# Gated-linear-attention scans on one core: the key multiplication of the next level in front of the weight split and the masked score copies

## The chip, the cores and the metric

The kernel runs on one core of a Trainium2 chip (TensorE, VectorE, ScalarE, GpSimd and SyncE, which issues most of the transfers). The metric is the device time of one execution in microseconds (us); less is better. Rows of the trace call the engines PE (matmuls), PEld (TensorE's weight loads), DVE (VectorE), ACT (ScalarE), POOL (GpSimd) and SP (SyncE).

## The reference

The input is one sequence of 512 tokens of width 1024, in float32. A first block (dilated attention, a gated delta net, a feed-forward) is followed by two layers of a second block. Each of these layers has a mixer sublayer with three mixers "a", "b", "c", and a feed-forward sublayer. Mixers a and c, and b with fixed decays, are bidirectional gated linear attention, four heads each:

```python
def bidirectional_scan(q, k_fwd, k_bwd, v, log_g_fwd, log_g_bwd):
    fwd = chunked_gated_linear_attention(q, k_fwd, v, log_g_fwd, True)
    bwd = flip(chunked_gated_linear_attention(flip(q), flip(k_bwd), flip(v), flip(log_g_bwd), False))
    return fwd + bwd
```

For a pair of tokens i and j the score is the sum over the channels of q[i] k[j] times the product of all gates between j and i. Head width is 128 in a and 64 in c. The mixers' outputs are normalised per head, gated, projected, merged and added to the residual.

## The kernel before, in words

**Weights and matmuls.** All products with weights run in split form: each float32 weight tile is rounded by ScalarE into a high part WH (line 1046, the rounding), VectorE subtracts it from the original into a low part WL (line 1659, the weight split), and TensorE makes three products per tile (lines 2400 and 2481). A job is a product with one weight tile of up to 128 x 2048 in two buffers; the split of the next job's weights is done while this job's matmuls run. Weight tiles are loaded by SyncE into three raw buffers.

**Scans.** In each of the two layers there are four scans of mixer a (one head of width 128 each) and two of mixer c (two heads of width 64 each), 12 in all. A scan covers the sequence by a binary tree: level 0 is the diagonal, and at level x, from 1 to 8, blocks of b = 2^(x-1) tokens exchange scores with their siblings. Before each level the keys KK and queries QQ are multiplied in place by the gates of that level, so that they carry the decay up to the border between siblings. Level 9 and what follows put scores, values and far states together.

**Who does what at a level.** TensorE runs the score matmuls of level x (line 2835 for levels 1 to 7, line 2844 for level 8) from a copy KS of the keys as weights and QQ as moving data, and then some parts of weight jobs (`fill`). ScalarE copies the keys into KS (`lane_keys`, line 1478), once the keys of the level before are done and TensorE is through with the old KS. VectorE multiplies the keys (line 2156) and the queries (line 2159), splits the next job's weights where the plan puts it (`fill`, from line 1895, calling `split`), evacuates finished jobs (lines 1845 and 1865), and copies the level's scores from PSUM into the score tile under the mask of that level (line 2168, once in a, twice in c). GpSimd makes the product of queries and first gates and the tree of gate products (lines 888 and 895).

**The order.** Each engine runs its instructions in the order of the program. The plan of which job's parts stand in which level is a list made before (`FILLED`, `parts`); `fill(st, slot)` issues an engine's share of it. On VectorE a scan before the change has this order at level x: the keys (waiting for the gates `lanes`, for the queries of the level before by `decayed`, and for KS by `k_lane`; at level 8 for TensorE's level 8 by `levels`), the queries (waiting for TensorE's level x), `fill` of slot x - 1, and the masked copy of level x (waiting for the masked copy before). In the scans 1 to 3 of mixer a, the previous head is finished beside the scan: behind level 1's masked copy VectorE multiplies it by its norm (line 2185), ScalarE rounds it (line 1512, the high part), and behind level 2's masked copy VectorE makes its low part (line 2190). On ScalarE the order is: copy of the keys of level 1, score copy of level 0, the head's root, `fill` of slot 0, then at each step the copy of the keys of the next level, at the first of them the head's high part, and `fill`.

TensorE's waits for level x + 1 are for `k_lane` (the copy KS of that level), `decayed` (the queries of level x) and `scores_put` (the masked copy of level x - 1, whose bank it writes).

Of the kernel before, what the change touches and what calls it, by code (L numbers as in the profile page):

```python
# [379 lines left out]
def program(nc, wstream, x_in, params_in, relb_in, walpha_in, wlow_in, cond_in, const_in, out):  # L380
    ctx = ExitStack()
    with ctx:
# [195 lines left out]
        def bc(ap, *dims):  # L578

            return bass.AP(ap.tensor, ap.offset, [list(ap.ap[0])] + [list(d) for d in dims])  # L580
# [5 lines left out]
        def lanes(t, b):  # L586

            return bc(t[:, :, :], [2 * b, S // (2 * b)], [S + b, 2], [1, b])
# [26 lines left out]
        def lane_gates(g1, gt, b, keys):  # L615

            n = S // b
            g = g1[:, :, :] if b == 1 else gt[:, :]
            at = 0 if b == 1 else tree_at(b)
            off, step = (n + 1, -(n + 1)) if keys else (1, n - 1)  # L620
            return bass.AP(g.tensor, g.offset + at + off, [list(g.ap[0]), [2, n // 2], [step, 2], [0, b]])
# [130 lines left out]
        def parts(st, slot):  # L752

            every, slots = FILLED[st], SLOTS[st[1]]
            spread = len(every) - (PARTS // 2 if st[1] == "a" and st[3] == 3 else 0)
            if slot == slots:
                return every[spread:]
            if slot < 0 or slot > slots:
                return []
            return every[spread * slot // slots:spread * (slot + 1) // slots]  # L760

        def ended(st, slot):

            late = {slot - 1: ("abg",)} if st[1] == "a" else {slot - 1: None}
            if st[1] == "a":
                late[slot - 2] = ("aqf", "av", "ga")
                if slot == SLOTS["a"]:
                    late[slot - 1] = late[slot] = None
            return [n for sl in sorted(late) for n, part in parts(st, sl)
                    if part == PARTS - 1 and (late[sl] is None or STEPS[n][1] in late[sl])]  # L770
# [877 lines left out]
        def _(dve):  # L1648
            TT, TS, STT = dve.tensor_tensor, dve.tensor_scalar, dve.scalar_tensor_tensor

            def split(wi, half=None):

                j = PRODUCTS[wi]
                if wi == 0:
                    dve.wait_ge(s["w_rounded"], half + 1)
                elif half != 1:
                    dve.wait_ge(s["w_rounded"], wi + 2)
                now = slice(j.size // 2 if half == 1 else 0, j.size // 2 if half == 0 else j.size)
                TT(WL[:, wi % 2, now], raw[:, j.load % RAW, now], WH[:, wi % 2, now].bitcast(F32), ALU.subtract  # L1659
                   ).then_inc(s["w_split"], 2 if half is None else 1)  # L1660
# [207 lines left out]
            def forget(layer, h):  # L1868

                a, done = aslot[h % 2], 3 * (forgets(("mix", "a", layer, h)) - 1)  # L1870
                lo, om = (t[:, layer - 1, h:h + 1] for t in (lbound, rest))
                dve.wait_ge(s["act_evac"], evacuated("abg", layer, h))
                dve.wait_ge(s["lb_dve"], 10)
                TS(a["G1"][:, :, :], a["G1"][:, :, :], om, lo, ALU.mult, ALU.add).then_inc(s["prep"], 1)
                TS(a["KK"][:, :, :], a["KK"][:, :, :], om, None, ALU.mult).then_inc(s["prep"], 1)
                dve.wait_ge(s["prep"], done + 1)
                TS(a["G1"][:, :, :], a["G1"][:, :, :], TINY, None, ALU.max).then_inc(s["prep"], 1)
# [8 lines left out]
            def end(n):  # L1886

                j = JOBS[n]
                _, kind, layer, i = STEPS[n]
                if j.last and kind in ("wout", "down", "up", "pa", "pb", "pc"):  # L1890
                    evacuate(n, j, kind, layer, i)
                if kind == "bv" and i == 1:
                    centered(layer, 1)

            def fill(st, slot):

                for n, part in parts(st, slot):
                    if part in (0, 2):
                        split(JOBS[n].w + 1, part // 2)
                for n in ended(st, slot):  # L1900
                    end(n)

                for n, part in parts(st, slot - 2):
                    if part == PARTS - 1 and STEPS[n][1] == "abg":
                        forget(STEPS[n][2], STEPS[n][3])
# [236 lines left out]
            def scan(st, u, hd, QQ, KK, g1, gt, hs):  # L2142

                sc0 = 7 * scan_before[st]
                for level in range(1, 9):
                    b = 2 ** (level - 1)
                    dve.wait_ge(s["lanes"], 8 * u + level)
                    if level == 1:
                        dve.wait_ge(s["levels"], 10 * u + 1)
                    if level > 1:  # L2150
                        dve.wait_ge(s["decayed"], 16 * u + 2 * (level - 1))
                    if level < 8:
                        dve.wait_ge(s["k_lane"], 7 * u + level)
                    else:
                        dve.wait_ge(s["levels"], 10 * u + level + 1)
                    TT(lanes(KK, b), lanes(KK, b), lane_gates(g1, gt, b, True), ALU.mult
                       ).then_inc(s["decayed"], 1)
                    dve.wait_ge(s["levels"], 10 * u + level + 1)
                    TT(lanes(QQ, b), lanes(QQ, b), lane_gates(g1, gt, b, False), ALU.mult
                       ).then_inc(s["decayed"], 1)  # L2160
                    fill(st, level - 1)
                    if level < 8:
                        for x, (e, ST) in enumerate(hs):
                            if level == 1:
                                dve.wait_ge(s["scores_copied"], copies_before[st] + x + 1)
                            else:
                                dve.wait_ge(s["scores_put"], sc0 + len(hs) * (level - 2) + x + 1)
                            dve.copy_predicated(bc(ST[:, :, :], [640, 4], [1, P]),
                                                bc(masks[:, level - 1, :], [0, 4], [1, P]),
                                                bank[4 + 2 * e + level % 2][:, :].rearrange("p (j t) -> p j t", j=4)  # L2170
                                                ).then_inc(s["scores_put"], 1)
                    if st[1] == "a" and st[3] > 0 and level == 1:
                        head_scaled(st, hd - 1)
                    if st[1] == "a" and st[3] > 0 and level == 2:
                        head_low(st, hd - 1, st[3] - 1)
                fill(st, 8)
                fill(st, 9)
                fill(st, 10)

            def head_scaled(st, hd):  # L2180

                sq, rr, tt = TEMPS[st[1]][0]
                dve.wait_ge(s["h_r"], hd + 1)
                dve.wait_ge(s["h_t"], hd + 1)
                TT(tt, tt, rr, ALU.mult).then_inc(s["h_y"], 1)

            def head_low(st, hd, y):

                dve.wait_ge(s["h_high"], hd + 1)
                TT(YL[:, y, :], TEMPS[st[1]][0][2], YH[:, y, :].bitcast(F32), ALU.subtract).then_inc(s["h_low"], 1)  # L2190
# [34 lines left out]
            for n, st in enumerate(STEPS):  # L2225
# [97 lines left out]
                elif st[0] == "mix":  # L2323
# [45 lines left out]
                    if kind == "c":  # L2369
                        scan(st, u, hd, cQQ, cKK, cG1, cGT, [(0, cST[0]), (1, cST[1])])  # L2370
                        finish(st, [(x, 2 * i + x, cg[:, x, :]) for x in range(2)], hd, layer)
                    else:
                        a = aslot[i % 2]
                        scan(st, u, hd, a["QQ"], a["KK"], a["G1"], a["GT"], [(i % 2, a["ST"])])
                        finish(st, [(i % 2, i, agate[:, i, :])], hd, layer)
                        fill(st, 11)
# [758 lines left out]
```

## Time and profile before

| | |
|---|---|
| time, median of three runs | 2751.9 us (2751.0, 2751.9, 2760.12) |
| the profiled execution | 2759.72 us, its span 2757.8 us |
| TensorE matmuls busy | 2688.0 us, 97% of the span |
| VectorE busy | 1446.7 us, 52% |
| ScalarE busy | 1124.3 us, 41% |
| GpSimd busy | 229.8 us, 8% |
| chain that ended last | TensorE 92%, VectorE 3%, ScalarE 2% |
| key multiplications, line 2156 | 96 instructions |
| masked copies, line 2168 | 112 instructions |

Busy times are sums over the whole span. In a timeline each row has the start and the length in us; a bracket at its end gives the idle time of the engine before it and what ended it. The end of an instruction is start plus length; the next one on the same engine may start a little before that.

### The profile page before, as it was taken

The page shows a single profiled execution, that of the slowest core. Times are in us where ns is not written, and L with a number is a line of the kernel's source. Part 1 is how long each engine was busy: PE and PEld are TensorE (multiplying, and loading weights), DVE is VectorE, ACT ScalarE, POOL GpSimd, SP SyncE. Part 2 cuts the span into 40 slices and gives each one's busy share as a digit, 9 for nine tenths or more (in the row PEclk, how much of TensorE's full clock was granted, in tenths as well). Part 3 has the DMA queues.
Part 4 walks back from the last instruction along what each step waited for, and adds up shares of the span by engine and source line. Part 5 has one row for each costly group of instructions (what it writes and reads, how often), then busy time and mean ns, then how long its engine had stood idle before and what let it go on. Part 6 is the DMA issues. An engine that isn't in the chain of part 4 may idle for free.

```text
span 2757.8 us, 39552 instructions
## 1 busy us (share of the span) xinstructions
PE 2688.0 (97%) x16938; PEld 2187.9 (79%) x16938; DVE 1446.7 (52%) x1871; ACT 1124.3 (41%) x1381; POOL 229.8 (8%) x205
## 2 busy tenths in 40 slices
PE   7999899999999999999999999999999999999998
PEld 5876867888887878777788888887787777888886
DVE  7586657443466665455564444556554455633322
ACT  4475344222244543455442222355425464422221
POOL 0012310000012110001010001010100010100000
PEclk9999999999999999999999999999999999999999
DMA  7530024433332124322343434321241212232221
GB/s 278 199 147 31 4 71 161 159 138 134 125 123 92 58 109 152 124 79 85 113 155 138 151 135 145 119 92 69 81 168 67 76 70 94 83 107 92 90 97 58
DMA packets 46293, 307.99 MB, mean 112 GB/s; under 512 B 5535, under 2 KB 6047, under 8 KB 12584
## 3 DMA queue, kind: packets, MB, share of 16 engines
q1 hardware_dynamic: 44136, 296.62, 29.4%
q0 software_dynamic: 1984, 8.85, 1.1%
q8 instruction: 134, 2.20, 0.3%
q14 instruction: 39, 0.32, 0.0%
HBM read 301.24 MB, written 2.12 MB: 110 GB/s over the span
## 4 chain that ended last, share of the span: by engine, by line
PE 92%; DVE 3%; ACT 2%; issue 1%; DMA 1%; POOL 1%; SPq 0%; DVEq 0%; ACTq 0%; POOLq 0%
PE bank L2481 71%; PE bank L2400 6%; PE bank L2620 2%; PE bank L2835 2%; PE bank L2460 2%; PE bank L2866 1%; PE bank L2891 1%; DVE WL L1659 1%; DMA raw<-in_wstream_dram 1%; PE bank L2548 1%; PE bank L3034 1%; DMA xT<-in_x_dram 0%; POOL eadd L918 0%; ACT WH L1046 0%; PE bank L2844 0%
## 5 line engine op out<-in xcount | busy, mean ns | idle before, releaser
L2481 PE MATMUL bank<-HH,WH 128*128 128x512 f32 x2192 | 875.0, 399 | 4.3 <-DVE WL L1659 2.4
L2481 PE MATMUL bank<-HH,WL 128*128 128x512 f32 x2192 | 854.8, 390 | 0.0
L2481 PE MATMUL bank<-HL,WH 128*128 128x512 f32 x2192 | 854.3, 390 | 0.0
L1659 DVE TENSOR_TENSOR WL<-raw,WH 128x2048 fp32r<-128x2048 f32 (+3 forms) x264 | 486.1, 1847 | 550.8 <-ACT WH L1046 550.6
L1046 ACT ACTIVATE WH<-raw 128x2048 fp32r<-128x2048 f32 (+2 forms) x221 | 395.2, 1788 | 338.0 <-PE bank L2481 312.9
L2481 PEld LDWEIGHTS bank<-HH,WH 128*128 128x128 f32 x2192 | 411.7, 188 | 102.8 <-issue 7.7
L2481 PEld LDWEIGHTS bank<-HH,WL 128*128 128x128 f32 x2192 | 411.5, 188 | 87.3
L2481 PEld LDWEIGHTS bank<-HL,WH 128*128 128x128 f32 x2192 | 411.9, 188 | 85.4 <-issue 4.1
L2481 PE MATMUL bank<-AH,WH 128*128 128x512 f32 x492 | 191.4, 389 | 0.0
L2481 PE MATMUL bank<-AL,WH 128*128 128x512 f32 x492 | 191.4, 389 | 0.0
L2481 PE MATMUL bank<-AH,WL 128*128 128x512 f32 x492 | 191.4, 389 | 0.0
L1702 DVE CUSTOM_DVE_ANT_0 raw<-raw,ctab 128x1024 f32<-128x1024 f32 x140 | 169.4, 1249 | 9.8 <-ACT ctab L1053 5.1
L1275 ACT ACTIVATE AH<-SG 128x512 fp32r<-128x512 f32 x66 | 40.6, 633 | 264.4 <-DVE SG L1841 264.4
L2400 PE MATMUL bank<-WH,HH 128*128 128x256 f32 x448 | 130.3, 291 | 1.2 <-DVE WL L1659 1.2
L1841 DVE TENSOR_TENSOR SG<-SG,bank 128x512 f32<-128x512 f32 x66 | 42.4, 683 | 167.6 <-PE bank L2481 166.4
L2400 PE MATMUL bank<-WL,HH 128*128 128x256 f32 x448 | 127.1, 284 | 0.0
L2400 PE MATMUL bank<-WH,HL 128*128 128x256 f32 x448 | 127.0, 284 | 0.0
L1151 ACT ACTIVATE SG<-bank 128x512 f32<-128x512 f32 x60 | 32.6, 596 | 211.6 <-PE bank L2481 211.6
L2481 PEld LDWEIGHTS bank<-AH,WL 128*128 128x128 f32 x492 | 92.3, 188 | 19.3
L2481 PEld LDWEIGHTS bank<-AL,WH 128*128 128x128 f32 x492 | 92.3, 188 | 19.1
L2481 PEld LDWEIGHTS bank<-AH,WH 128*128 128x128 f32 x492 | 92.3, 188 | 19.1
L906 POOL TENSOR_TENSOR nadd<-nsq 128x512 f32<-128x512 f32 x6 | 12.6, 2094 | 1079.1 <-ACT nsq L1104 794.2
(436 smaller groups left out, 3480.5 us busy)
## 6 DMA issues: line engine op xcount, KB each, us to landing
raw<-in_wstream_dram SPq DMA_DIRECT2D x254, 1024.0 KB, 4.8
raw<-in_wstream_dram SPq DMA_DIRECT2D x24, 512.0 KB, 3.3
raw<-in_wstream_dram SPq DMA_DIRECT2D x12, 768.0 KB, 4.3
bgamma<-in_consts_dram POOLq DMA_DIRECT2D x2, 1288.0 KB, 6.1
xT<-in_x_dram SPq DMA_DIRECT2D x2, 1024.0 KB, 11.3
raw_early<-in_wstream_dram SPq DMA_DIRECT2D x1, 2048.0 KB, 10.0
bturn<-bqk POOLq DMA_DIRECT2D x8, 256.0 KB, 4.4
out_dram<-ost SPq DMA_DIRECT2D x4, 512.0 KB, 2.7
```

What stands on the lines that cost most here:

```text
L1046: A(WH[:, wi % 2, now], raw[:, j.load % RAW, now], ACT.Copy).then_inc(s["w_rounded"], 1)
L1151: A(dst, src, f, scale=scale).then_inc(s["act_evac"], 1)
L1275: A(AH[:, 2 * i + m, :], SG[:, m, :], ACT.Copy).then_inc(s["f_high"], 1)
L1659: TT(WL[:, wi % 2, now], raw[:, j.load % RAW, now], WH[:, wi % 2, now].bitcast(F32), ALU.subtract).then_inc(s["w_split"], 2 if half is Non ...
L1702: dve.tensor_tensor_reduce(src, src, ctab[:, :], 1.0, 0.0, ALU.mult, ALU.add, mod[:, layer, g, k:k + 1]).then_inc(s["ada_mac"], 1)
L1841: TT(SG[:, m, :], SG[:, m, :], o[m][:, :], ALU.mult).then_inc(s["dve_evac"], 1)
L2400: i = MM(o, a, b, start=first and n == 0, stop=last and n == total - 1)
L2460: last = MM(o[m][:, :], a, b, start=j.first and u == 0 and q == 0, stop=u == j.units - 1 and q == 2)
L2481: last = MM(o[m][:, :], a, b, start=j.first and u == 0 and q == 0, stop=j.last and u == j.units - 1 and q == 2)
L2548: MM(bank[4][:, :], ones[:, :], nsq[:, k % 2, :], start=k == 0, stop=k == KD - 1).then_inc(s["n_sum"], 1)
L2620: last = MM(dst[hp, chunk(n)], lhs[hp, chunk(n)], rhs(hp, chunk(n)), start=True, stop=True)
L2835: last = MM(o[keys, out_c], KS[pr, P * j + 64 * x:P * j + 64 * x + 64], qs, start=True, stop=True)
```

## The change

VectorE's part of `scan` makes the keys of the next level directly behind the queries of this level, in front of `fill` and the masked copy. Levels 1 and 8 keep their keys at the start of the level. The counts of the semaphores stay as they are, since keys and queries still alternate.

```diff
                 sc0 = 7 * scan_before[st]
-                for level in range(1, 9):
+
+                def faded_keys(level):
+
                     b = 2 ** (level - 1)
                     dve.wait_ge(s["lanes"], 8 * u + level)
...
                         dve.wait_ge(s["levels"], 10 * u + level + 1)
                     TT(lanes(KK, b), lanes(KK, b), lane_gates(g1, gt, b, True), ALU.mult
                        ).then_inc(s["decayed"], 1)
+
+                faded_keys(1)
+                for level in range(1, 9):
+                    b = 2 ** (level - 1)
+                    if level == 8:
+                        faded_keys(8)
                     dve.wait_ge(s["levels"], 10 * u + level + 1)
                     TT(lanes(QQ, b), lanes(QQ, b), lane_gates(g1, gt, b, False), ALU.mult
                        ).then_inc(s["decayed"], 1)
+                    if level < 7:
+                        faded_keys(level + 1)
                     fill(st, level - 1)
```

## Rows read from the trace of the kernel before

**Rows 1.** The page, busy time of each engine.
```profile
PE 2688.0 (97%) x16938; PEld 2187.9 (79%) x16938; DVE 1446.7 (52%) x1871; ACT 1124.3 (41%) x1381; POOL 229.8 (8%) x205
```

**Rows 2.** Groups by line, weight loads of line 2835: busy, mean, idle before.
```profile
L2835 PEld LDWEIGHTS bank<-a_QQ,a_KS 128*64 128x64 f32 x896 | 32.0, 137 | 20.6 <-issue 17.3 <-ACT a_KS L1478 2.0 <-POOL a_QQ L888 0.7
L2835 PEld LDWEIGHTS bank<-cQQ,cKS 64*64 64x64 f32 x896 | 16.3, 134 | 13.3 <-issue 7.1 <-ACT cKS L1478 6.2
```

**Rows 3.** Timeline of VectorE, third mixer, layer 1, first scan.
```profile
1213.90 1.18 DVE L2159 TENSOR_TENSOR cQQ<-cQQ,cG 128x512 f32<-128x512 f32 x1
1215.49 1.22 DVE L1659 TENSOR_TENSOR WL<-raw,WH 128x1024 fp32r<-128x1024 f32 x1 [0.40 <-ACT WH L1046]
1216.63 1.34 DVE L2168 COPY_PREDICATED cST<-masks,bank 128x512 f32<-128x512 uint8 x2
1217.86 0.67 DVE L2156 TENSOR_TENSOR cKK<-cKK,cGT 128x512 f32<-128x512 f32 x1
1218.46 0.68 DVE L2159 TENSOR_TENSOR cQQ<-cQQ,cGT 128x512 f32<-128x512 f32 x1
...
1222.03 0.68 DVE L2159 TENSOR_TENSOR cQQ<-cQQ,cGT 128x512 f32<-128x512 f32 x1
...
1228.53 0.69 DVE L2159 TENSOR_TENSOR cQQ<-cQQ,cGT 128x512 f32<-128x512 f32 x1 [0.95 <-PE bank L2835]
...
1236.53 0.67 DVE L2159 TENSOR_TENSOR cQQ<-cQQ,cGT 128x512 f32<-128x512 f32 x1
```

**Rows 4.** Timeline of ScalarE, the same scan.
```profile
1213.52 1.94 ACT L1046 ACTIVATE WH<-raw 128x2048 fp32r<-128x2048 f32 x1
1215.32 0.71 ACT L1478 ACTIVATE cKS<-cKK 128x512 f32<-128x512 f32 x1
1218.57 0.63 ACT L1478 ACTIVATE cKS<-cKK 128x512 f32<-128x512 f32 x1 [2.54 <-DVE cKK L2156]
```

**Rows 5.** Timeline of TensorE, the same scan: level 3, then the next job.
```profile
1219.26 0.69 PE L2835 MATMUL bank<-cQQ,cKS 64*64 64x64 f32 x32 [0.88 <-ACT cKS L1478]
...
1221.38 0.39 PE L2481 MATMUL bank<-HH,WH 128*128 128x512 f32 x1
```

**Rows 6.** VectorE's line 2298, a chain: one line's durations (ns), three in the timeline.
```profile
L2298 DVE SCALAR_TENSOR_TENSOR CO<-cvb,params,CO x36: 750/752/2425, 122.9 to 188.3; 128x512 f32<-128x512 f32 x36
...
176.54 2.32 DVE L2298 SCALAR_TENSOR_TENSOR CO<-cvb,params,CO 128x512 f32<-128x512 f32 x3
```

**Rows 7.** Timeline of TensorE, third mixer, layer 2, first scan, level 3.
```profile
2194.88 0.69 PE L2835 MATMUL bank<-cQQ,cKS 64*64 64x64 f32 x32 [0.88 <-ACT cKS L1478]
```

**Rows 8.** Timeline of VectorE and ScalarE, third mixer, layer 1, second scan.
```profile
1283.73 1.18 DVE L2159 TENSOR_TENSOR cQQ<-cQQ,cG 128x512 f32<-128x512 f32 x1 [1.06 <-PE bank L2835]
...
1283.98 0.73 ACT L1478 ACTIVATE cKS<-cKK 128x512 f32<-128x512 f32 x1
```

**Rows 9.** Timeline of VectorE, first mixer, layer 1, second scan.
```profile
882.08 1.17 DVE L2159 TENSOR_TENSOR a_QQ<-a_QQ,a_G 128x512 f32<-128x512 f32 x1 [2.47 <-PE bank L2835]
883.08 0.75 DVE L2168 COPY_PREDICATED a_ST<-masks,bank 128x512 f32<-128x512 uint8 x1
...
885.68 0.69 DVE L2159 TENSOR_TENSOR a_QQ<-a_QQ,a_GT 128x512 f32<-128x512 f32 x1 [0.68 <-PE bank L2835]
...
889.86 0.68 DVE L2159 TENSOR_TENSOR a_QQ<-a_QQ,a_GT 128x512 f32<-128x512 f32 x1
```

**Rows 10.** Timeline of ScalarE, the same scan.
```profile
884.43 0.63 ACT L1512 ACTIVATE YH<-ttt 128x512 fp32r<-128x512 f32 x1 [1.59 <-DVE ttt L2185]
...
886.78 0.62 ACT L1478 ACTIVATE a_KS<-a_KK 128x512 f32<-128x512 f32 x1
```

**Rows 11.** Timeline of TensorE, the same scan, level 4.
```profile
892.07 0.69 PE L2835 MATMUL bank<-a_QQ,a_KS 128*64 128x64 f32 x16
```

**Rows 12.** TensorE's pause behind the third mixer's scan, and the granted clock (PEclk) after it.
```profile
1251.12 1.12 PE L2891 MATMUL bank<-sqt,ones 128*128 128x512 f32 x2 [2.19 <-ACT sqt L1491]
...
1252.30:1255.50 3.20, 3.20 (x11) 2.17 (x11) 0.31 (x1) 3.16 (x5) 0.00 (x0) 0.50 0.00 0
```

## The prediction, made before the changed kernel was run

> **What bounds the kernel now.** I read the page first, then the list of instruction groups by line, then the per-engine timelines of four of the scans, in order of time. The page says that TensorE is busy for 97% of the span [rows 1], so the change can pay only where TensorE stands still for something that VectorE's order of work delays. The list shows where that is: the score matmuls of line 2835 (levels 1 to 7) waited with their weight loads 6.2 us for the copied keys in the third mixer and 2.0 us in the first, over all twelve scans; the rest of their idle time is "issue" [rows 2]. Everything that this edit could remove is therefore at most 8.2 us, 0.30% of the time. About 0.3% is also what a measurement of this kernel can tell from no change.
>
> Names from here on: Lx is TensorE's score matmul of level x, kx and qx are VectorE's multiplications of keys and queries at level x, KSx is ScalarE's copy of the keys that Lx loads as weights. By the code, Lx+1 needs qx, KSx+1 and the masked copy of level x-1; KSx+1 needs kx and the end of Lx; qx needs the end of Lx; kx+1 needs KSx+1 and the end of qx.
>
> **What the change moves.** Nothing is added or removed: no instruction, no transfer, no queue other than VectorE's. In each of 12 scans, six key multiplications (k2 to k7) move in front of the weight split, the other evacuations and the masked copies of the level before. Before: q1, split, copies, k2, q2. After: q1, k2, split, copies, q2. The work between two q's is the same. Two things change: kx+1 ends earlier, and it can no longer use the split and the copies as cover for its two waits. Those waits are the edit's price, and behind each stand the split, the copies and q of the next level.
>
> **What an earlier key could give.** The only large stalls are L2 and L3 of the third mixer's first scan in each layer. L3 started at 1219.26 after 0.88 us of idling, released by KS3 [rows 5], which ended at 1218.57 + 0.63 = 1219.20 [rows 4]. But q2 ended at 1218.46 + 0.68 = 1219.14 [rows 3], and L3 needs it too. An earlier key alone gains 0.06 us there. L2's stall comes from KS2, which stood on ScalarE behind a 1.94 us weight rounding [rows 4], not behind VectorE.
>
> **What the waits cost there.** q1 ended at 1213.90 + 1.18 = 1215.08 [rows 3]; KS2 ended at 1215.32 + 0.71 = 1216.03 [rows 4]. Before, VectorE used this gap for the split, from 1215.49, as soon as the rounding was done. Now k2 stands first and the split behind it waits for KS2. From a ScalarE end to its waiter the trace shows 0.03 us (rounding 1215.46, split 1215.49 [rows 3, 4]) and 0.06 us (KS3 1219.20, L3 1219.26). I take 0.05, with 0.03 and twice 0.06 as bounds. So k2 starts at 1216.08; to the next start it takes 0.60, the split 1.14, the two copies 1.23 (differences of starts in rows 3); q2 starts at 1219.05 instead of 1218.46 and ends at 1219.73. **L3 is 0.53 us later.**
>
> A second price is new on every level: k now follows q directly and waits for its end. Independent instructions of this kind overlap by 0.08 us (0.68 long, 0.60 from start to start [rows 3]). A chain in which each waits for the one before shows none: three instructions of 0.75 us (a median over that line) take 2.32 us, 0.785 from start to start [rows 6]. That is 0.03 us behind the end, so 0.11 us more for each k. The VectorE page of the Trainium skill ("VectorE: DVE Perf Modes", section "The DRAIN you can't avoid") reports that chained instructions with a semaphore each took no longer than without, so this price would be nothing by it, and the sum below about 0.5 us smaller. Rows 6 say otherwise, and I go by them.
>
> With it, q3 starts at 1219.05 + 0.71 + 0.60 + 1.14 + 1.23 = 1222.73 against 1222.03 before (k3 behind q2, then split and copies), so L4 is some 0.64 us late. The second split, now behind k3, runs from 1220.36 to 1221.58; TensorE's next job, which reads it and began at 1221.38, has itself moved to 1221.9 [rows 5], so 0.3 us of cover is left, and beyond that L4 would wait for q3 anyway. The transfers that SyncE starts once a split is done fill a buffer of three in turn, which is read three loads later; some 1 us there is covered by the jobs between. At q5 VectorE had 0.95 us of idle time before [rows 3], which takes up its own lag, and TensorE's 0.64 remains. From there k6 (which waits for q5, and for KS6, which starts together with q5) and k7 put 0.14 and 0.11 us on top, since a long evacuation leaves VectorE no idle time until q7. q7, at 1236.53 before [rows 3], comes 0.89 us later, and L8, which needs it, moves by the same. Behind L8 all of the scan's end hangs on TensorE's own progress, so nothing is given back: 0.9 us. The same scan of the second layer has the same stall to the hundredth (0.88 [rows 7]): **1.8 us together.** Bounds: without the 0.11 and with the shortest latency 0.6 each, with 0.12 at each of some five hand-overs 1.3 each, so 1.2 to 2.6 for the two.
>
> **What is covered.** In the other third-mixer scan KS2 ended at 1283.98 + 0.73 = 1284.71, before q1's end at 1283.73 + 1.18 = 1284.91 [rows 8]: nothing there. In the first scan of the first mixer ScalarE is in time but for KS7, which stands behind the evacuation of a job; k7, the split and q7 then slip into idle time, and TensorE's job parts of level 7 hide it: nothing. In the other six scans of the first mixer a previous head is normalised beside the scan, and there the cover is thin. In the one shown, k2 would start 0.03 us behind q1's end (882.08 + 1.17), at 883.28, and the masked copy 0.60 later, at 883.88 instead of 883.08 [rows 9]. The head's multiplication behind it is 0.8 us late, and with it on ScalarE the head's high part, begun at 884.43, the weight rounding behind it and KS3, which ended at 886.78 + 0.62 = 887.40 [rows 10]: now 888.2. So k3, put behind q2 (ending at 886.37 [rows 9]), waits 1.9 us for KS3, to 888.25; the split, the copy and the head's low part follow. Its old place was behind them. With 0.60 for k3, 1.14 for the split and 0.60 for each of the two others (as in rows 3), q3 starts at 891.2 and ends at 891.9, against 889.86 and 890.55 before. L4 began at 892.07 [rows 11], so some 0.1 us of cover is left out of 1.5. The other five scans are alike. I take nothing for the six; with 0.12 instead of 0.03 to 0.05 at the four hand-overs on the way they would cost up to 0.2 each, which lifts the upper bound to 3.8.
>
> **The sum.** The profiled execution took 2759.72 us (its span of 2757.8 and 1.9 around it); with 1.8 it would be 2761.5. It is itself 7.8 us above the median shown and agrees with the slowest of the three runs (2760.12); against the median, 2751.9 + 1.8 = **2753.7**.
>
> **Rivals.** (1) *No cost at all*: the waits fall into idle time that I overlooked, or L8's lag is given back. Time 2751.9. For it: VectorE idles at q5. Against: L3 stands directly behind q2.
>
> (2) *The keys are what L3 waits for.* The trace names KS3 as L3's releaser, and if q2 did not slip, the 0.88 us of both layers would go: 2750.1. At most the whole 8.2 us of rows 2 would go: 2743.7. The Perfetto Trace Analysis page of the Trainium skill (section "Optimization Strategy") advises to find what releases a gap and make that dependency start sooner, which would recommend this edit; rows 3 and 5 show a second dependency 0.06 us behind the first. Against it: q2's start is worked out as later, not equal.
>
> (3) *The clock.* In the first layer's scan TensorE stood still for 2.19 us until 1251.12, and in the 3.2 us from 1252.3 the granted clock was 0.50, the lower level of 1.2 GHz [rows 12]. Half speed over 3.2 us is worth 1.6 us. If L3's longer pause (1.4 us) brings such a drop in each layer: 2751.9 + 1.8 + 3.2 = 2756.9. Against: the drop is seen behind a longer pause. "TensorE: Matmul & The Clock Gate" of the Trainium skill (section "HAM oscillation") warns that idle gaps of TensorE bring the lower clock, and rows 12 agree.
>
> (4) *Slower: six first-mixer scans lose their cover.* Place: L4. It decides once q3 is more than 0.1 us later than I work out, say because KS3 comes out one ScalarE operation further back than in my order. Price: such an operation, a 1.94 us rounding [rows 4], less the 0.1, in each of six scans: 11.0 us, with the third mixer's 1.8 a time of 2764.7. For it: VectorE's stand at k3 is sure, and 1.4 of 1.5 us of cover goes. Against: ScalarE's order is written out and I followed it; VectorE idles before later q's and takes a lag up there.
>
> That the change doesn't do what it says is excluded by its text: the order of one engine's instructions is what the program says.
>
> **How the numbers follow.** Forecast 0.60, (1) 0.12, (2) 0.06, (3) 0.12, (4) 0.10. Only (4) lies beyond 0.3% (8.3 us) by itself, and the largest form of (2) nearly reaches it. The three runs shown spread by 9.1 us, so a median of three may by itself land at 2760; that adds 0.01 to slower, and 0.05 on the other side stand for it and for (2). Faster 0.05, same 0.84, slower 0.11. The range takes in (1), (3), the bounds (up to 2755.7) and most of the run spread: 2748 to 2761. Beyond lie most of (4) and the top of (2).
>
> **What would show it.** Right: in the first scan of the third mixer k2 directly behind q1 but idle some 1 us for KS2; L3 later, released by q2 with an idle time near 1.4 us; every k 0.7 us behind its q; in the first mixer k3 waiting for KS3, with L4 on time. Wrong: k2 without a wait; L3 nearer to L2 than before; TensorE idle before L4 of the first mixer's later scans; a lower granted clock around L3.

## The result, and the profile after

| | before | changed | ratio (95%) |
|---|---|---|---|
| first measurement, 20 runs each | 2753.98 us | 2761.09 us (2757.71 to 2765.86) | 1.0023 (1.0016 to 1.0029) |
| second, 35 and 12 runs | 2755.82 us | 2759.17 us | 1.0015 (1.0005 to 1.0025) |
| third, 23 and 12 runs | 2756.44 us | 2758.40 us | 1.0012 (1.0002 to 1.0023) |

The ratio comes with each result; it is not the quotient of the two medians beside it, which lie 7.1, 3.4 and 2.0 us apart. The changed kernel is slower by 0.12 to 0.23%, by these ratios 3.3 to 6.3 us (the expectations below say 6.2 for the first and 4.1 for the second), which is inside the 0.3% taken as no change. The forecast was 2753.7 us, 1.8 us over before, with a range of 2748 to 2761: the first measurement lies 7.4 us above the forecast, at the very end of the range (0.09 us past it). The sign and the place of the 1.8 us were right; they were too small. How much of the first measurement's 6 us belongs to the change is the main question below.

The page of the changed kernel, its line of busy times (of before: [rows 1]):

```profile
PE 2684.0 (97%) x16938; PEld 2186.1 (79%) x16938; DVE 1453.3 (53%) x1871; ACT 1124.2 (41%) x1381; POOL 224.5 (8%) x205
```

The instructions are those of before, the busy shares agree within one point, and the profiled execution took 2759.35 us with a span of 2757.5. The one shown of before took 2759.72: **two single executions can't be compared by their spans here**, since those of one kernel spread over some 12 us (before in the second measurement: 2750.17 to 2762.49). What can be compared is a stretch with a common start. All times below are therefore counted from the start of a scan's L1. For that the starts in before are needed. The timeline of all engines there: L1 of the first mixer's scan of [rows 9 to 11], then KS1, k1, L1, L4 and L8 of the third mixer's scan of [rows 3 to 5].

```profile
881.15 0.88 PE L2835 MATMUL bank<-a_QQ,a_KS 128*64 128x64 f32 x16
...
1211.80 0.87 ACT L1478 ACTIVATE cKS<-cKK 128x512 f32<-128x512 f32 x1
...
1212.81 1.14 DVE L2156 TENSOR_TENSOR cKK<-cKK,cG 128x512 f32<-128x512 f32 x1 [8.72 <-ACT cKS L1478]
1212.94 0.89 PE L2835 MATMUL bank<-cQQ,cKS 64*64 64x64 f32 x32
...
1222.83 0.69 PE L2835 MATMUL bank<-cQQ,cKS 64*64 64x64 f32 x32
...
1237.26 1.16 PE L2844 MATMUL bank<-cQQ,cKK 64*128 64x128 f32 x16
```

The third mixer's first scan in the changed kernel, timeline of TensorE, levels 1, 3, 4 and 8, and then L1 and L3 of the same scan in layer 2 (lines behind the scan's code are 10 higher: 2835 is now 2845):

```profile
1208.32 0.89 PE L2845 MATMUL bank<-cQQ,cKS 64*64 64x64 f32 x32
...
1215.27 0.69 PE L2845 MATMUL bank<-cQQ,cKS 64*64 64x64 f32 x32 [1.51 <-DVE cQQ L2167]
...
1219.03 0.69 PE L2845 MATMUL bank<-cQQ,cKS 64*64 64x64 f32 x32
...
1233.87 1.16 PE L2854 MATMUL bank<-cQQ,cKK 64*128 64x128 f32 x16 [0.29 <-DVE cQQ L2167]
...
2185.33 0.89 PE L2845 MATMUL bank<-cQQ,cKS 64*64 64x64 f32 x32
...
2192.28 0.69 PE L2845 MATMUL bank<-cQQ,cKS 64*64 64x64 f32 x32 [1.51 <-DVE cQQ L2167]
```

L1 stands at 1212.94 before and 1208.32 now, so 4.62 is added to compare. L3 comes 1215.27 + 4.62 = 1219.89, against 1219.26 [rows 5]: 0.63 us late. Its idle time grew from 0.88 to 1.51, and the releaser is now the queries (q2) instead of KS3, as forecast. L4 comes 1219.03 + 4.62 = 1223.65, 0.82 us late, and L8 1233.87 + 4.62 = 1238.49, 1.23 us late; L8 has an idle time that it did not have. Layer 2 repeats it, with the same 6.95 us from L1 to L3 (1215.27 - 1208.32 and 2192.28 - 2185.33).

Timeline of VectorE in the same scan (keys are line 2158, queries 2167, masked copies 2178, the split 1659):

```profile
1209.28 1.18 DVE L2167 TENSOR_TENSOR cQQ<-cQQ,cG 128x512 f32<-128x512 f32 x1
1211.53 0.69 DVE L2158 TENSOR_TENSOR cKK<-cKK,cGT 128x512 f32<-128x512 f32 x1 [1.07 <-ACT cKS L1478]
1212.14 1.22 DVE L1659 TENSOR_TENSOR WL<-raw,WH 128x1024 fp32r<-128x1024 f32 x1
1213.27 1.32 DVE L2178 COPY_PREDICATED cST<-masks,bank 128x512 f32<-128x512 uint8 x2
1214.49 0.68 DVE L2167 TENSOR_TENSOR cQQ<-cQQ,cGT 128x512 f32<-128x512 f32 x1
1215.26 0.69 DVE L2158 TENSOR_TENSOR cKK<-cKK,cGT 128x512 f32<-128x512 f32 x1
...
1218.25 0.68 DVE L2167 TENSOR_TENSOR cQQ<-cQQ,cGT 128x512 f32<-128x512 f32 x1
...
1224.72 0.69 DVE L2167 TENSOR_TENSOR cQQ<-cQQ,cGT 128x512 f32<-128x512 f32 x1 [0.18 <-PE bank L2845]
1225.55 0.69 DVE L2158 TENSOR_TENSOR cKK<-cKK,cGT 128x512 f32<-128x512 f32 x1
...
1230.52 0.67 DVE L2167 TENSOR_TENSOR cQQ<-cQQ,cGT 128x512 f32<-128x512 f32 x1
1231.29 0.69 DVE L2158 TENSOR_TENSOR cKK<-cKK,cGT 128x512 f32<-128x512 f32 x1
...
1233.14 0.67 DVE L2167 TENSOR_TENSOR cQQ<-cQQ,cGT 128x512 f32<-128x512 f32 x1
```

And of ScalarE, KS2 and KS6:

```profile
1210.70 0.70 ACT L1478 ACTIVATE cKS<-cKK 128x512 f32<-128x512 f32 x1
...
1224.78 0.64 ACT L1478 ACTIVATE cKS<-cKK 128x512 f32<-128x512 f32 x1 [4.31 <-PE bank L2845]
```

This is the whole mechanism in rows. k2 stands directly behind q1 and idles 1.07 us for KS2; the split and the copies, which used that gap before [rows 3], queue behind it. q2 is at 1214.49 + 4.62 = 1219.11 instead of 1218.46. Idle before q5, 0.95 before, is 0.18 now: VectorE's lag is taken up there, TensorE's is not. In the list of groups the weight loads of line 2845 wait less for KS in the third mixer, and the rest of their idle time is put down to "issue" (of before: [rows 2]):

```profile
L2845 PEld LDWEIGHTS bank<-cQQ,cKS 64*64 64x64 f32 x896 | 16.4, 134 | 15.1 <-issue 12.9 <-ACT cKS L1478 2.2
```

Of the 6.2 us of waiting for copied keys 2.2 are left, so the edit did what it says, and yet the idle time rose from 13.3 to 15.1. The matmuls of that line name the queries: they idled 3.1 us before, all of it for KS, and 4.8 us now, 3.0 of it for QQ and 1.3 for KS.

In the first mixer, the scan of [rows 9 to 11] in the changed kernel, timeline of all engines (L1, KS3, k3, q3, L4):

```profile
873.62 0.88 PE L2845 MATMUL bank<-a_QQ,a_KS 128*64 128x64 f32 x16
...
880.09 0.61 ACT L1478 ACTIVATE a_KS<-a_KK 128x512 f32<-128x512 f32 x1
...
880.84 0.69 DVE L2158 TENSOR_TENSOR a_KK<-a_KK,a_GT 128x512 f32<-128x512 f32 x1 [1.99 <-ACT a_KS L1478]
...
883.80 0.68 DVE L2167 TENSOR_TENSOR a_QQ<-a_QQ,a_GT 128x512 f32<-128x512 f32 x1
...
884.58 0.69 PE L2845 MATMUL bank<-a_QQ,a_KS 128*64 128x64 f32 x16
```

k3 idles 1.99 us for KS3 (1.9 was worked out), and L4 comes 884.58 - 873.62 = 10.96 us behind L1, against 892.07 - 881.15 = 10.92 [rows 11]: 0.04 us late. The cover of 0.1 us was real, and it is just used up.

### The profile page after: what moved, and what is told of

It reads as the page before. It is cut to its first block and busy times, and to the rows that moved or that the text cites. A ratio compares the mean times of both kernels' runs of the same rounds, so it can differ in the third digit from the quotient of the medians.

```text
span 2757.5 us, 39552 instructions
## 1 busy us (share of the span) xinstructions
PE 2684.0 (97%) x16938; PEld 2186.1 (79%) x16938; DVE 1453.3 (53%) x1871; ACT 1124.2 (41%) x1381; POOL 224.5 (8%) x205
## 5 line engine op out<-in xcount | busy, mean ns | idle before, releaser
L1702 DVE CUSTOM_DVE_ANT_0 raw<-raw,ctab 128x1024 f32<-128x1024 f32 x140 | 169.5, 1250 | 9.3 <-ACT ctab L1053 5.1
```

Of the source, the lines that this page charges most:

```text
L1702: dve.tensor_tensor_reduce(src, src, ctab[:, :], 1.0, 0.0, ALU.mult, ALU.add, mod[:, layer, g, k:k + 1]).then_inc(s["ada_mac"], 1)
```

## The experiments

Four theories stand against each other. **A**: the price is the order on VectorE in the third mixer's first scan of each layer. **B**: it is in the first mixer's six later scans. **C**: TensorE's granted clock drops more often. **D** (formed after the first four runs): some of it belongs to the rewritten program, not to the order. All variants are made from one text, in which a function `early(level)` says which keys stand ahead:

```diff
+                    if level == 8 or level > 1 and not early(level):
+                        faded_keys(level)
                     dve.wait_ge(s["levels"], 10 * u + level + 1)
                     TT(lanes(QQ, b), lanes(QQ, b), lane_gates(g1, gt, b, False), ALU.mult
                        ).then_inc(s["decayed"], 1)
+                    if level < 7 and early(level + 1):
+                        faded_keys(level + 1)
```

Each row of this table is one kernel: what it moves, in microseconds from L1 against before, in the third mixer's first scan of layer 1 (layer 2 agrees within 0.06), where "end" is the first matmul behind the scan (line 2891 of before, [rows 12]); then the ratio to before; then the difference from the before runs beside it at equal granted clock. The last comes from a straight line through the 204 runs of the experiments' three sessions, with one slope for all, 2.2 us per 0.001 of clock; its standard error is 0.5.

| kernel | L3 | L4 | L8 | end | ratio (95%) | at equal clock |
|---|---|---|---|---|---|---|
| e0, before again | 0.00 | 0.00 | 0.00 | +0.02 | 1.0004 (0.9993 to 1.0014) | +0.9 |
| e1, third mixer only | +0.63 | +0.81 | +1.22 | +1.23 | 1.0009 (1.0000 to 1.0017) | +4.1 |
| e2, first mixer only | 0.00 | 0.00 | 0.00 | +0.01 | 0.9992 (0.9983 to 1.0001) | +1.0 |
| e3, all but the third mixer's k2 | 0.00 | +0.27 | +0.70 | +0.71 | 1.0009 (1.0000 to 1.0018) | +3.3 |
| f1, order of before, new text | -0.01 | 0.00 | 0.00 | 0.00 | 0.9998 (0.9988 to 1.0007) | -0.8 |
| f2, changed kernel again | +0.63 | +0.80 | +1.23 | +1.23 | 1.0015 (1.0005 to 1.0025) | +2.5 |
| f3, split behind q2 | -0.95 | -0.48 | -0.46 | -0.46 | 1.0010 (1.0000 to 1.0019) | -1.5 |
| f4, the third mixer's k2 only | +0.63 | +0.63 | +0.64 | +0.63 | 1.0009 (1.0000 to 1.0019) | +0.9 |
| g1, split behind q2 again | -0.95 | -0.44 | -0.44 | -0.42 | 0.9991 (0.9981 to 1.0002) | -2.4 |
| g2, changed kernel a third time | +0.63 | +0.80 | +1.24 | +1.27 | 1.0012 (1.0002 to 1.0023) | +2.3 |

e0 and f1 should read zero in the last column and read +0.9 and -0.8. That is how far a column of times can be trusted here, while the columns of the trace repeat to some hundredths.

**e0, before again.** No edit.

> The kernel before, run as a kernel of its own, as a control: ratio 1.000, and a second trace of it. Theory A (the measured 6 us are the third mixer's first scans, some 1.2 us each in the trace of the changed kernel, and otherwise clock drops and transfers that come and go from run to run): the mean granted clock of its runs scatters as in the changed kernel, between 0.993 and 0.996, and level 3 of the third mixer's first scans again stalls for 0.88 us. Theory C (the drops come with the change's longer pauses): its runs lie at 0.995 and above, clearly higher than those of the changed kernel.

Measured 2754.59 us against 2756.00 for the before runs beside it, every score matmul in its place: two traces of one kernel agree within 0.02 us inside the scans.

**e1, third mixer only**, and **e2, first mixer only**.

```diff
+                    return level < 8 and st[1] == "c"
```

```diff
+                    return level < 8 and st[1] == "a"
```

> Early keys in the third mixer's four scans alone, the first mixer's eight scans in the order of before. Theory A: the whole cost stays, 3 to 6 us (ratio 1.001 to 1.0022), with level 3 stalling 1.5 us in the first scan of each layer and 1.2 us lost per such scan up to level 8. Theory B (the first mixer's six later scans carry most of it): under 2 us.

> Early keys in the first mixer's eight scans alone, the third mixer's in the order of before. Theory A: no more than 0.3 us in the trace from level 1 to level 8 of all eight scans together, ratio 1.000. Theory B: 3 us or more (ratio above 1.001), seen as a shift of level 4 in the later scans.

Measured 2758.52 and 2756.91 us. In the trace the third mixer alone has all of the full change's shifts; the first mixer alone has 0.03 to 0.06 us at L4 of each of its six later scans, about 0.25 together, and nothing else inside the scans. e2's ratio is below 1, and at equal clock it stands where e0 does. B falls. e1's median is 2.5 us over the before runs beside it, under the 3 to 6 expected, though its shifts in the trace came as expected.

**e3, all but the third mixer's k2**, and **f4, k2 only**.

```diff
+                    return 2 < level < 8 or level == 2 and st[1] == "a"
```

```diff
+                    return level == 2 and st[1] == "c"
```

> As the changed kernel, but in the third mixer the keys of level 2 alone go back behind split and masked copies; the others stay early. If the wait for the copied keys of level 2 is the cost: level 3 stalls 0.9 us again, some 0.4 us are left per first scan (keys chained behind queries from level 3 on), 0.8 us in both layers, ratio 1.0003. If the chaining of each key behind its queries is the larger part: over 0.8 us left per such scan. If the clock follows level 3's pause, the clock of its runs is that of the kernel before.

> The kernel of before; only the keys of level 2 in the third mixer's scans stand directly behind the queries of level 1, so that VectorE waits there for KS2 with the split and the copies behind it. Theory A with parts that add up: 1.23 us (all keys early) less 0.71 (all but k2) is 0.52 us per first scan: L3 0.6 us late as in the full change, and 0.5 to 0.6 us at the end; 1.0 to 1.2 us over before, ratio 1.0004. Rival (VectorE's idle time at q5 gives it back): L3 0.6 us late, the end 0.2 or less. Rival (the chaining of later keys does nothing of its own): the end 1.2 us late as in the full change.

Measured 2758.61 us for e3 (before beside it 2756.00) and 2758.17 for f4 (2755.82): the times don't tell them apart from the full change. The trace splits the 1.23 us in two. The timeline of TensorE in e3, L1, L4 and L8:

```profile
1207.05 0.89 PE L2849 MATMUL bank<-cQQ,cKS 64*64 64x64 f32 x32
...
1217.21 0.69 PE L2849 MATMUL bank<-cQQ,cKS 64*64 64x64 f32 x32 [0.18 <-issue]
...
1232.07 1.16 PE L2858 MATMUL bank<-cQQ,cKK 64*128 64x128 f32 x16 [0.29 <-DVE cQQ L2171]
```

and in f4, L1, L3 and L8:

```profile
1208.37 0.89 PE L2849 MATMUL bank<-cQQ,cKS 64*64 64x64 f32 x32
...
1215.31 0.70 PE L2849 MATMUL bank<-cQQ,cKS 64*64 64x64 f32 x32 [1.50 <-DVE cQQ L2171]
...
1233.33 1.16 PE L2858 MATMUL bank<-cQQ,cKK 64*128 64x128 f32 x16
```

In f4 the wait for KS2 delays L3 by 0.63 us, and L8 is as late, no more and no less: nothing is given back at q5. In e3, with k2 at its old place, L3 is on time, and the other keys alone cost 0.70 at L8, twice what the forecast's terms give for them (0.11 + 0.14 + 0.11 = 0.36) and between the 0.4 and the 0.8 that its expectation set apart. Not all of that is the chaining of k behind q, since in e3 k3 waits for KS3 too. Timeline of VectorE in e3, q2 and k3:

```profile
1212.57 0.68 DVE L2171 TENSOR_TENSOR cQQ<-cQQ,cGT 128x512 f32<-128x512 f32 x1
1213.44 0.69 DVE L2162 TENSOR_TENSOR cKK<-cKK,cGT 128x512 f32<-128x512 f32 x1 [0.19 <-ACT cKS L1478]
```

Here k3 starts 0.87 us behind q2's start, in the full change 0.77 (1215.26 - 1214.49). These 0.10 us are nearly all of the 0.11 by which the two parts, 1.34 together, exceed the 1.23 of both, and by which f4's 0.63 exceeds the 0.52 that its expectation got by subtraction.

**f1, order of before in the new text**, and **f2, changed kernel again** (no edit).

```diff
+                    return False
```

> The text of the changed kernel (keys in a function of their own), but every key multiplication at the start of its level: VectorE's order is that of before. Theory A (the price is the order of VectorE in the third mixer's first scans, and nothing else is systematic): ratio 1.000, time within 1 us of before, every score matmul 0.00 us from its place in before. Theory D (part of the 6 us belongs to the rewritten program, as the late weight transfer near 1020 us, 8.3 us from issue to landing in the changed kernel and 6.9 us before, suggests: it stands ahead of every scan that the third-mixer-only kernel alters): the transfer takes over 8 us here too, TensorE waits 2.2 us instead of 0.7 behind it, and the time is 1.5 to 3 us over before.

> The changed kernel once more. Theory A: the scans of the third mixer end 1.23 us late again, each layer's first one, and the six later scans of the first mixer together 0.2 us, 2.7 us in all; the time is 2.7 us over before (ratio 1.001). Theory D: 4 to 6 us over before (ratio 1.0015 to 1.0022), with the transfer near 1020 us again over 8 us. If the transfer takes 6.9 us this time and the ratio is still above 1.0015, the late transfer is not the rest.

Measured 2754.04 and 2759.17 us. f1 is the kernel of before in time and, with one exception, in trace: L2 of the first mixer's fourth scans comes 0.3 us sooner behind L1, as it does in some scans of the changed kernel. So the rewritten text costs nothing by itself; D in that form falls. f2 repeats every shift of the first trace inside the third mixer's scans. By its ratio, 4.1 us, and with the transfer over 8 us again, it came out as D expected, so D's observation stands: the late transfer is real. TensorE's wait behind it, in f1 and in e1, whose order up to there is the same on every engine:

```profile
1024.20 0.50 PE L2495 MATMUL bank<-HH,WH 128*128 128x512 f32 x1 [0.70 <-DVE WL L1659]
```

```profile
1023.50 0.50 PE L2495 MATMUL bank<-HH,WH 128*128 128x512 f32 x1 [2.17 <-DVE WL L1659]
```

The wait is 0.70 to 0.73 us in four traces (before, e0, f1, f4), 1.63 in e3, and 2.08 to 2.33 in the other seven, among them f3 and g1, which don't touch the first mixer's order. So it is not the order of the scans that decides. But the loss is not small, and it is not given back. The first matmul behind the first mixer's fourth scan, ahead of the transfer, in before and then in the changed kernel:

```profile
1000.07 1.02 PE L2891 MATMUL bank<-sqt,ones 128*128 128x512 f32 x2
```

```profile
992.46 1.02 PE L2901 MATMUL bank<-sqt,ones 128*128 128x512 f32 x2
```

From there to L1 of the third mixer it takes 1212.94 - 1000.07 = 212.87 us before and 1208.32 - 992.46 = 215.86 in the changed kernel, 2.99 more. It is 212.83 or 212.84 in e0, f1 and f4, 213.73 in e3, 214.18 in f2, and 215.79 to 216.00 in the other six (e1, e2, f3, g1, g2 and the changed kernel). In those six 1.4 to 1.6 us is the longer wait itself. The rest goes with the granted clock, which falls behind the wait in these six traces, and not in the six others. The 3.2 us from the wait's end in the changed kernel (the clock is the third number from the end; f1 has 14 matmuls at 1.00 there):

```profile
1023.18:1026.38 3.20, 3.20 (x9) 2.58 (x10) 3.17 (x7) 0.00 (x0) 0.00 (x0) 0.62 0.00 0
```

With the scans' 2.7 us, worked out below, the changed kernel's trace is thus 5.7 us behind that of before in these stretches, the size of the first measurement's difference. That every execution of a kernel has this loss is not shown, since each kernel left one trace, and one kernel speaks against it: f3 and g1 would stand some 2 us over before with it, and they measured 1.9 over and 3.5 under. The traces also show something beside the lateness. A packet of 16 KB on queue q8 (its kind in the trace is "instruction") starts 24.34 to 24.63 us behind the matmul shown (1000.07 in before) in the four traces with the short wait, and 23.56 to 23.99 us in the eight others; the transfer, issued 18.0 us behind that matmul, lands at 24.87 to 24.93 and at 25.80 to 26.50. An earlier packet that holds up the rest of the transfer would explain the lateness. No run moved the packet alone, so that is argued and not shown.

**f3, split behind q2**, tried as the version that the working points to: the opposite move, with q2 ahead.

```diff
-                    fill(st, level - 1)
+                    if not (st[1] == "c" and st[3] == 0 and level == 1):
+                        if st[1] == "c" and st[3] == 0 and level == 2:
+                            fill(st, 0)
+                        fill(st, level - 1)
```

> The kernel of before; only in the first scan of the third mixer in each layer, the weight split of slot 0 stands behind the queries of level 2 instead of in front of the masked copies of level 1. Theory A (VectorE works without a pause from the split to the queries of level 4, and there this sum of work, not one key, sets the pace): L3 starts 0.8 us earlier, but L4 only by the 0.4 us that VectorE idled for the rounding in front of the split, and the end of the scan by as much: 0.4 us per scan, 0.8 us off the time, ratio 0.9997. Rival (a stall removed at L3 is kept): 0.85 us per scan, 1.7 us off the time. Rival (the next job needs the split sooner): the job behind L3 waits, and nothing is gained or the scan ends later.

Timeline of VectorE in f3: q1, the copies, k2, q2, and both splits behind it.

```profile
1211.33 1.18 DVE L2159 TENSOR_TENSOR cQQ<-cQQ,cG 128x512 f32<-128x512 f32 x1
1212.35 1.36 DVE L2171 COPY_PREDICATED cST<-masks,bank 128x512 f32<-128x512 uint8 x2
1213.60 0.67 DVE L2156 TENSOR_TENSOR cKK<-cKK,cGT 128x512 f32<-128x512 f32 x1
1214.27 0.69 DVE L2159 TENSOR_TENSOR cQQ<-cQQ,cGT 128x512 f32<-128x512 f32 x1
1214.88 2.35 DVE L1659 TENSOR_TENSOR WL<-raw,WH 128x1024 fp32r<-128x1024 f32 x2
```

Timeline of TensorE in f3, L1, L3 and L4:

```profile
1210.37 0.89 PE L2838 MATMUL bank<-cQQ,cKS 64*64 64x64 f32 x32
...
1215.74 0.70 PE L2838 MATMUL bank<-cQQ,cKS 64*64 64x64 f32 x32
...
1219.78 0.69 PE L2838 MATMUL bank<-cQQ,cKS 64*64 64x64 f32 x32 [0.41 <-ACT cKS L1478]
```

L3 has no idle time left and comes 5.37 us behind L1, 0.95 sooner than before (1219.26 - 1212.94 = 6.32). At L4 half of that is gone in a new wait of 0.41: VectorE works without a pause up to there, and the same sum of work ends only about as much sooner as the idle time ahead of the split, 0.40 [rows 3], was saved. This is theory A's expectation for the trace; the rival that the stall's gain is kept fails, and the next job does not wait for its split.

**g1, f3 once more**, and **g2, the changed kernel a third time**. f3's median of 2757.72 us contradicts its trace, so both were run again.

> The kernel with the split behind the queries of level 2 once more. In its trace the two first scans of the third mixer ended 0.48 us earlier each, yet its median lay 1.9 us above before, at a mean granted clock of 0.9938 over its runs against 0.9950 for before. Theory A (the clock's drops fall by chance, the order is worth what the trace shows): the mean clock comes back to 0.995 and the median lies 1 us under before, within 1.5 us. Rival (this order itself brings more clock drops): a mean clock of 0.994 again and a median 1 to 3 us over before. In both the scans end 0.48 us early in the trace.

> The changed kernel a third time, for the size of its difference: 6.2 us between the medians the first time, 4.1 the second; the scans in the trace account for 2.7. Theory A (2.7 us is all that belongs to the order): compared at equal granted clock, run by run, 2.7 us over before, within 1.2; the difference of the medians 2 to 5 us. Rival (something else of some 3 us comes with the order every time): 5 to 6 us at equal clock too.

Measured 2752.93 and 2758.40 us. The same kernel is 1.9 us over before in one session (mean granted clock over its runs 0.9938) and 3.5 us under it in the next (0.9953), with the same trace inside the scans. So this order does not bring the drops, and eleven runs don't average them out. g1's 3.5 us under before is more than the 1 +- 1.5 expected; g2's 2.0 us between the medians is at the low end of the 2 to 5 expected, and its 2.3 at equal clock is within 1.2 of 2.7. Sorted by the granted clock of each run, the median times are as follows; the changed runs are those of all three measurements, the before runs those of the experiments' sessions, and the few at 0.992, 0.997 and 0.998 are left out:

| clock | before, 91 runs | changed, 44 runs | difference |
|---|---|---|---|
| 0.993 | 2760.18 (20) | 2763.51 (8) | +3.3 |
| 0.994 | 2758.08 (11) | 2761.66 (8) | +3.6 |
| 0.995 | 2756.13 (25) | 2758.90 (14) | +2.8 |
| 0.996 | 2754.06 (28) | 2757.88 (12) | +3.8 |

Weighted by the changed kernel's runs this is 3.3 us (the line through the runs of the second and third session gives 2.5 and 2.3). The trace accounts for 2 x 1.23 + 0.25 = 2.7. What is left, between -0.4 and +0.6, is less than e0 and f1 differ from zero, and the before runs of the three sessions themselves differ by 1.4 us at equal clock. C is not seen in the runs: the changed kernel's mean clock was 0.9944, 0.9946 and 0.9948 in its three measurements, that of the before runs beside the experiments 0.9945, 0.9950 and 0.9950; 0.0004 would be 0.9 us, and with a scatter of 0.0011 to 0.0014 from run to run (standard deviation) the mean of twelve runs is no surer than that. The rest of the first measurement's 6 us is not shown to belong to the change: the late transfer and the drop behind it are of that size in the trace, but its before runs have no clock listed, so they can't be sorted the same way.

## Why the prediction was right, and where it was short

- **Place and mechanism: right.** k2 idles 1.07 us for KS2, split and copies queue behind it, L3 is released by q2 after 1.51 us, the second scan of the third mixer is unmoved, the first mixer's k3 waits for KS3 and its L4 is 0.04 us late. All but the second scan, which stands under what is covered, were on the list of what would show the steps right. e1, e2, e3 and f4 show each part by itself.
- **The term that was mis-sized** is "0.9 us" per first scan of the third mixer, "1.8 us together". It measured 1.23 and 1.24. Each hand-over was priced too low:

| step | in the prediction | measured in the rows above |
|---|---|---|
| k2 behind KS2's end | 0.05 | 1211.53 - (1210.70 + 0.70) = 0.13 |
| q2 later | 0.59 | 0.65 |
| L3 later | 0.53 | 0.63 |
| k3 behind q2: surcharge | 0.11 | 1215.26 - 1214.49 = 0.77, less 0.60: 0.17 |
| L4 later | 0.64 | 0.82 |
| k6, which waits for q5 and KS6 | 0.14 | 1225.55 - 1224.72 = 0.83, less 0.60: 0.23 |
| k7 behind q6 | 0.11 | 1231.29 - 1230.52 = 0.77, less 0.60: 0.17 |
| L8 later | 0.89 | 1.23 |

The measured terms close: 0.65 + 0.17 + 0.23 + 0.17 = 1.22.

- **Why they were too low.** For the hand-over from KS to a key multiplication the rounding's 0.03 us [rows 4] and L3's 0.06 were taken, and 0.06 also from q2 to L3, where it is 0.10 (1215.17 to 1215.27). The trace of before had the very pair: k1 starts at 1212.81 behind KS1's end at 1211.80 + 0.87 = 1212.67 (the rows of before shown above), 0.14 us. For the chain, line 2298's gap behind the end, 0.03, was carried over [rows 6]; there it is 0.09 (1214.49 + 0.68 = 1215.17 to 1215.26). The distance from start to start would have come nearer: 0.785 there, 0.77 here. Against 0.60 for independent instructions it gives 0.185, where 0.17 was measured. The section "The DRAIN you can't avoid" of the Trainium skill's page "VectorE: DVE Perf Modes" reports that for a row of copies a semaphore after each costs nothing extra. For these multiplications the trace has 0.60 us from start to start without a wait and 0.77 with one, so that does not carry over to them.
- **Two slips in the working**, which change no verdict: its own q3 comes 1222.73 - 1222.03 = 0.70 us late, but 0.64 was carried on to L4, which follows q3; and without the 0.11 three times in each of two layers the sum would be some 0.7 us smaller, not 0.5.
- **The first mixer at 0: right.** 0.25 us over six scans, within the 0.2 each that the upper bound gave.
- **Rival 1 (no cost)** falls with f4: nothing is given back at q5. **Rival 2 (the keys are what L3 waits for)** falls with L3's releaser: the waiting for keys fell by 4 us and the idle time rose.
- **Rival 3 (the clock)** falls: in the changed kernel TensorE pauses 1.51 us at L3 and the granted clock stays at 1.00, the upper level, over the whole of 1205 to 1250 and 2170 to 2218; the drop behind the wait near 1023 us, shown above, is not at L3 (first five columns of a row: stretch, its length, busy time of PE, PEld and DVE; the clock is the third from the end):

```profile
1205.00:1250.00 45.00, 40.14 (x426) 29.84 (x425) 32.21 (x46) 18.56 (x26) 0.00 (x0) 1.00 0.20 72
2170.00:2218.00 48.00, 45.33 (x453) 35.67 (x454) 30.34 (x41) 20.50 (x26) 6.24 (x8) 1.00 0.20 70
```

- **Rival 4 (six scans lose their cover)** did not come: KS3 stood where ScalarE's order put it.
- **The level.** 2753.7 was 1.8 over a median of 2751.9 from three runs. Before's medians were later 2753.98 to 2756.44, so the anchor itself was 2.1 to 4.5 us low, more than the whole effect forecast. That 2761.09 came out at the end of the range and not far beyond it is owed to the room left there for the spread of the runs and for rival 3, not to the mechanism: that part was luck. By difference, the forecast was 1.8, and 2.7 is in the scans of the trace; the 3.0 us ahead of them, at the late transfer, are no part of the prediction.

**Still open**: what makes the weight transfer near 1020 us late in some builds, and in how many executions; whether the 0.6 us that sorting by clock leaves are anything (e1 and e3 stand at +4.1 and +3.3 in their session, or +3.2 and +2.4 against e0 instead of the other before runs, where the scans of their traces account for 2.5 and 1.6, and the late transfer for 3.0 and 0.9 more); what k5 waits for (0.44 us, put down to "issue"). It costs nothing, as q5 waits for L5 anyway.

## What to carry to other kernels

An instruction that is ready early but waits must not be put in front of work that is ready: on an engine that works in order, the wait moves to everything behind it. Here VectorE's gap for KS2 was being used by the split; f3, which fills the gap with work that is ready and lets the next matmul's input go first, gains 0.4 to 0.5 us per scan by the trace where the change loses 1.23. In f3 half of the stall removed at L3 showed up again at L4, since VectorE's unbroken work up to there ended only about 0.4 us sooner; so follow a removed stall for two levels before counting it.

When a change is worth 3 us of 2750 and single runs differ by 10, compare traces from a common start and sort times by granted clock; the ratio may have the wrong sign (f3 1.0010, g1 0.9991, one kernel). Compare the stretches that the edit does not touch as well: here one of them, 190 us ahead of the third mixer's scan, differs by up to 3 us between builds. And price a hand-over by a row with the same two engines and the same kind of instruction, start to start.

## What the runs showed of the hardware that was not expected

**The spread of the runs goes mostly with the granted clock.** A run's mean clock lies between 0.992 and 0.998, and its time falls by 2.2 us per 0.001; what is left around that line is 1.4 us (standard deviation). The drops don't follow from the pauses alone: behind the third mixer's scan TensorE pauses for 2.19 or 2.20 us in every trace, and in half of the twelve (before, e1, e3, f3, f4, g2) the clock falls behind it, in half not. Windows over the work behind that pause, first in e1, then in the changed kernel (the clock is the third number from the end):

```profile
1249.30:1252.50 3.20, 3.20 (x13) 2.56 (x12) 0.23 (x1) 3.16 (x5) 0.00 (x0) 0.53 0.00 0
```

```profile
1249.00:1252.20 3.20, 3.20 (x25) 2.83 (x24) 0.22 (x1) 3.16 (x5) 0.00 (x0) 1.00 0.00 0
```

In the same time TensorE ran 13 matmuls in the one and 25 in the other; [rows 12] showed the first case only.

**Hand-overs.** ScalarE's copy to a VectorE multiplication takes 0.13 to 0.14 us (KS1 to k1, KS2 to k2, KS3 to k3: 880.84 - 880.70), while ScalarE's rounding to the split took 0.03 [rows 3, 4], and a VectorE multiplication to a dependent one 0.09. The split's is not always so short: in before, the rounding that ends at 1025.02 + 1.92 = 1026.94 is followed by its split at 1027.04, 0.10 us later. What makes it 0.03 in the scan is not known.
